# A gated delta rule in chunks of 64 tokens inside a fused decoder layer

**Trace summary.** One profiled execution on the slowest core, in us unless ns is written; L12 is line 12 of the kernel. 1 busy time (PEld: TensorE's weight loads), 2 busy tenths in 40 slices (PEclk: granted clock), 3 DMA queues, 4 the chain that ended last, 5 costly groups with the idle time before them and its releaser, 6 DMA issues. The chain is left out here.

```text
span 1112.0 us, 15416 instructions; the slowest of 8 cores (1090.5 to 1112.0 us)
## 1 busy us (share of the span) xinstructions
PE 928.9 (84%) x6106; PEld 782.5 (70%) x6106; DVE 562.9 (51%) x1140; ACT 406.2 (37%) x659; POOL 243.5 (22%) x136
## 2 busy tenths in 40 slices
PE   2789969999999276746988967998998469999997
PEld 2678858888888164524767946776787359999996
DVE  3647893663000155693694488577323446433432
ACT  6555323322211113423434342542542454333422
POOL 4324121321110111300200121120001013443341
PEclk9999989999999586876978876996999679999999
DMA  8323121223221886418326331620310757445511
GB/s 237 99 70 132 57 81 70 92 93 125 85 75 67 171 199 158 112 58 197 87 72 156 100 123 29 136 58 15 77 32 23 238 226 281 171 170 188 207 61 38
DMA packets 104167, 129.69 MB, mean 117 GB/s; under 512 B 55776, under 2 KB 79520, under 8 KB 99616
## 3 DMA queue, kind: packets, MB, share of 16 engines
q1 hardware_dynamic: 101072, 116.26, 35.8%
q10 hardware_dynamic: 3024, 12.45, 2.8%
HBM read 104.61 MB, written 24.08 MB: 116 GB/s over the span
## 5 line engine op out<-in xcount | busy, mean ns | idle before, releaser
L70 PE MATMUL proj_acc<-layer_h_hi,proj_w_hi 128*128 128x512 f32 (+2 forms) x456 | 167.8, 368 | 0.0
L71 PE MATMUL proj_acc<-layer_h_lo,proj_w_hi 128*128 128x512 f32 (+2 forms) x456 | 166.5, 365 | 0.0
L72 PE MATMUL proj_acc<-layer_h_hi,proj_w_lo 128*128 128x512 f32 (+2 forms) x456 | 166.3, 365 | 0.0
L276 POOL TENSOR_TENSOR proj_w_lo<-proj_w_raw,proj_w_hi 128x1024 fp32r<-128x1024 f32 x25 | 66.3, 2652 | 215.8 <-ACT proj_w_hi L294 215.6
L70 PE MATMUL out_bank<-out_h_hi,out_gu_hi 128*128 128x256 f32 x352 | 100.4, 285 | 3.7 <-POOL out_gu_lo L2126 3.7
L71 PE MATMUL out_bank<-out_h_lo,out_gu_hi 128*128 128x256 f32 x352 | 100.4, 285 | 0.0
L72 PE MATMUL out_bank<-out_h_hi,out_gu_lo 128*128 128x256 f32 x352 | 100.3, 285 | 0.0
L2121 POOL TENSOR_TENSOR out_w_lo<-out_w_raw,out_w_hi 128x1024 fp32r<-128x1024 f32 x22 | 73.8, 3358 | 111.0 <-ACT out_w_hi L2197 111.0
L72 PEld LDWEIGHTS proj_acc<-layer_h_hi,proj_w_lo 128*128 128x128 f32 x456 | 86.0, 189 | 13.2
L70 PEld LDWEIGHTS proj_acc<-layer_h_hi,proj_w_hi 128*128 128x128 f32 x456 | 86.1, 189 | 13.0
L71 PEld LDWEIGHTS proj_acc<-layer_h_lo,proj_w_hi 128*128 128x128 f32 x456 | 86.1, 189 | 12.9
(11 more groups left out here) (294 smaller groups left out, 1925.1 us busy)
## 6 DMA issues: line engine op xcount, KB each, us to landing
out_gu_raw<-in_w_gate_up SPq DMA_DIRECT2D x22, 1024.0 KB, 5.8
proj_w_raw<-in_w_in SPq DMA_DIRECT2D x26, 512.0 KB, 3.5
form_bc<-rows SPq DMA_DIRECT2D x16, 768.0 KB, 6.3
out_w_raw<-in_w_down SPq DMA_DIRECT2D x22, 512.0 KB, 3.4
turn_xt<-in_x SPq DMA_DIRECT2D x16, 512.0 KB, 4.2
proj<-proj_work ACTq DMA_DIRECT2D x6, 1024.0 KB, 4.3
form_kv<-proj SPq DMA_DIRECT2D x16, 384.0 KB, 4.9
at<-form_bc SPq DMA_DIRECT2D x16, 384.0 KB, 3.0
```

The costliest lines, as they stand in the source:

```text
L70: pe.matmul(out, w_hi, a_hi, start=start, stop=False)
L71: pe.matmul(out, w_hi, a_lo, start=False, stop=False)
L72: return pe.matmul(out, w_lo, a_hi, start=False, stop=stop)
L276: pool.tensor_tensor(w_lo[:, r % SPLIT, :], w_raw[:, r % RAW, :], w_hi[:, r % SPLIT, :].bitcast(F32), ALU.subtract).then_inc(lo_done, 1)
```

**Starting point.**

- median of 3 runs: 1115.83 us (1115.75 to 1116.24)
- the profiled execution: 1113.81 us
- its slowest core, on which all rows are read: span 1112.0 us; the others 1090.5 and up
- TensorE matmuls: 928.9 us busy (84%), 6106
- TensorE weight loads: 782.5 us (70%)
- VectorE: 562.9 us (51%), 1140
- ScalarE: 406.2 us (37%), 659
- GpSimd: 243.5 us (22%), 136
- projection, mixers, rest: 363.0, 503.4, 245.6 us

**Reference program.**

```python
def chunked_gated_delta(q, k, v, g, beta):      # c = DN_CHUNK = 64
    gam = jnp.cumsum(g, axis=-1)
    decay = jnp.exp(jnp.where(causal, gam[..., :, None] - gam[..., None, :], NEG))
    kk = jnp.einsum("bhnid,bhnjd->bhnij", k, k)
    a_mat = jnp.where(strict, kk * beta[..., :, None] * decay, 0.0) + jnp.eye(c, dtype=f32)
    u = lax.linalg.triangular_solve(a_mat, v * beta[..., None], ...)
    w = lax.linalg.triangular_solve(a_mat, k * (beta * jnp.exp(gam))[..., None], ...)
    qk = jnp.einsum("bhnid,bhnjd->bhnij", q, k) * decay
    ...
    def step(state, inp):
        u_c, w_c, qk_c, qd_c, kd_c, gt_c = inp
        v_new = u_c - jnp.einsum("bhck,bhkv->bhcv", w_c, state)
        o_c = jnp.einsum("bhck,bhkv->bhcv", qd_c, state) + jnp.einsum("bhcs,bhsv->bhcv", qk_c, v_new)
        state = state * gt_c[..., None, None] + jnp.einsum("bhck,bhcv->bhkv", kd_c, v_new)
        return state, o_c
```

**Change tried.** A chunk is now 64 tokens, as in the reference, and a tile holds two. Within a tile nothing couples the halves any more: l, v and VectorE's two subtractions go, and u is one set of 12 products, which alternate between the two diagonal quadrants. Decays, kk and masked products are 64 columns wide instead of 128; kk becomes 12 products in four quadrants. The carry does two chunks one after the other: for each, w times the state in two banks (A and B), two subtractions on VectorE (`vn` A and B), the state's product, and one addition. The state is 64 columns wide, without the zero blocks. The slots of `dn_kd` go from 8 to 10. The broadcast of the rows is issued as two DMAs of half the partitions, and the totals of decays are kept for each chunk. The table of places has a PACE of 15, FAST of 15, APPLY of 112.4, CARRY of 128.7, and NSA_TO of 340.

In the projection the steps of the Conformer stand two positions later on each engine, the first four tiles of x are loaded ahead of the first weights, and ScalarE takes roots two tiles ahead instead of three.

```diff
-            between = {2: softplus, 7: decays, 9: cf_squares, 11: cf_root, 13: cf_out}
+            between = {2: softplus, 7: decays, 11: cf_squares, 13: cf_root, 15: cf_out}
...
             for t in range(NT):
-                if t + 3 < NT:
-                    root(t + 3)
+                if t + 2 < NT:
+                    root(t + 2)
                 take_turned(t)
+                if 1 <= t < 1 + EARLY:
+                    split(t - 1)
...
-            between = {1: small_by_token, 2: log_decay, 5: summed_decay, 8: decay_rows, 9: cf_center, 12: cf_scale}
+            between = {1: small_by_token, 2: log_decay, 5: summed_decay, 8: decay_rows, 11: cf_center, 14: cf_scale}
...
-            between = {2: turn_small, 5: sum_decays, 8: turn_decays, 9: cf_mean, 11: cf_variance}
+            between = {2: turn_small, 5: sum_decays, 8: turn_decays, 11: cf_mean, 13: cf_variance}
...
-        sp.dma_start(self.bc[:, b, :, :, :], sh.rows[:, t * DN_HEADS * P:(t + 1) * DN_HEADS * P]
-                     .rearrange("r (h t) -> r h t", t=P).partition_broadcast(P)).then_inc(self.bc_in[b], 16)
+        for c, own in enumerate(CHUNKS):
+            sp.dma_start(self.bc[own, b, :, :, :], sh.rows[c, :, t * DN_HEADS * CHUNK:(t + 1) * DN_HEADS * CHUNK]
+                         .rearrange("r (h i) -> r h i", i=CHUNK).partition_broadcast(CHUNK)).then_inc(self.bc_in[b], 16)
...
+                for own in CHUNKS:
+                    for G, rows in zip("AB", halves):
+                        other = sh.qn[rows, t - NT + OWN_TILES, m, own] if n else self.kn[rows, m, own]
+                        last = pe.matmul(self.bank.of(x + G, t)[own, m * CHUNK:(m + 1) * CHUNK], self.kn[rows, m, own], other,
+                                         start=True, stop=True)
+                        if m == 2 and own is CHUNKS[1]:
+                            last.then_inc(me.step(x + G), 1)
...
-        for h in range(DN_HEADS):
-            last = dve.tensor_scalar(E[:, h, :], E[:, h, :], sh.gates[:, t, 6 + h:7 + h], 0.0, ALU.subtract, ALU.min)
-        last.then_inc(me.step("diff"), 1)
+        dve.tensor_tensor(E, E, sh.gates[:, t, 6:12][:, :, None].to_broadcast([P, DN_HEADS, CHUNK]), ALU.subtract).then_inc(me.step("off"), 1)
+        dve.wait_ge(me.sem, me.after("off", t))
+        dve.tensor_scalar(E, E, 0.0, None, ALU.min).then_inc(me.step("diff"), 1)
...
-        self.pe = Steps(sc.sem("pe"), ["y x uA uB lA lB vA vB wt"] * NT)
-        self.v = Steps(sc.sem("dve"), ["xt rA rB"] * NT)
-        self.a = Steps(sc.sem("act"), ["y uA uB vA vB wt"] * NT)
+        self.pe = Steps(sc.sem("pe"), ["y x uA uB wt"] * NT)
+        self.v = Steps(sc.sem("dve"), ["xt"] * NT)
+        self.a = Steps(sc.sem("act"), ["y uA uB wt"] * NT)
...
-        for G in "AB":
-            products("u" + G, lambda h: sh.xt_pack[up, g % 2, i, h, :], lambda h: sh.bk[up, slot, :, h, :], up)
-        yield 8
-        for G in "AB":
-            pe.wait_ge(a.sem, a.after("u" + G, t))
-            products("l" + G, lambda h: self.AT[up, t % 2, h, half:P], lambda h: sh.UW[up, t % 2, :, h, :], low)
-        yield 10.5
-        for G in "AB":
-            pe.wait_ge(v.sem, v.after("r" + G, t))
-            products("v" + G, lambda h: sh.xt_pack[low, g % 2, i, h, :], lambda h: sh.bk[low, slot, :, h, :], low)
-        yield 13
-        pe.wait_ge(a.sem, a.after("vB", t))
+        for k, G in enumerate("AB"):
+            self.bank.take(pe, "u" + G, t)
+            for q in range(3):
+                h = 3 * k + q
+                for own in CHUNKS:
+                    last = pe.matmul(self.bank.of("u" + G, t)[own, q * P:(q + 1) * P], sh.xt_pack[own, g % 2, i, HX.index(h), :],
+                                     sh.bk[own, slot, :, h, :], start=True, stop=True)
+            last.then_inc(me.step("u" + G), 1)
+        yield 9
+        pe.wait_ge(a.sem, a.after("uB", t))
...
-        self.S, self.Sg = sb("S", [P, 3, P]), sb("Sg", [P, 3, P])
+        self.S, self.Sg = sb("S", [P, 3, DH]), sb("Sg", [P, 3, DH])
...
+        for c, own in enumerate(CHUNKS):
+            yield 5 * c
+            if c == 0:
+                pe.wait_ge(a.sem, a.after("wt", t))
+            self.state_in(pe, c, t)
+            for name in ("ws", "o1") if full else ("ws",):
+                for G in "AB":
+                    self.bank.take(pe, f"{name}{c}{G}", t)
+                for m in range(3):
+                    for G, rows in zip("AB", CHUNKS):
+                        lhs = sh.WT[rows, b, m, own] if name == "ws" else sh.qn[rows, n, m, own]
+                        last = pe.matmul(self.bank.of(f"{name}{c}{G}", t)[own, m * DH:(m + 1) * DH], lhs, self.S[rows, m, :],
+                                         start=True, stop=True)
+                        if m == 2:
+                            last.then_inc(me.step(f"{name}{c}{G}"), 1)
+                yield 5 * c + 1
+            yield 5 * c + 2
+            pe.wait_ge(v.sem, v.after(f"vn{c}B", t))
+            if full:
+                self.bank.take(pe, f"o2{c}", t)
+                for h in range(DN_HEADS):
+                    last = pe.matmul(self.bank.of(f"o2{c}", t)[own, h * DH:(h + 1) * DH], sh.QK[own, n, HX.index(h), :],
+                                     sh.UW[own, b, 0, h, :], start=True, stop=True)
+                last.then_inc(me.step(f"o2{c}"), 1)
+            self.bank.take(pe, f"sn{c}", t)
...
+                for r, rows in enumerate(CHUNKS):
+                    last = pe.matmul(self.bank.of(f"sn{c}", t)[rows, m * DH:(m + 1) * DH], sh.kd[own, t % sh.KD_SLOTS, m, rows],
+                                     sh.UW[own, b, 0, 2 * m + r, :], start=True, stop=True)
+            last.then_inc(me.step(f"sn{c}"), 1)
...
+            for r, G in enumerate("AB"):
+                dve.wait_ge(pe.sem, pe.after(f"ws{c}{G}", t))
+                dve.tensor_tensor(U[own, :, r, :], U[own, :, r, :], product(f"ws{c}{G}"), ALU.subtract).then_inc(me.step(f"vn{c}{G}"), 1)
...
+            dve.wait_ge(pe.sem, pe.after(f"sn{c}", t))
+            dve.wait_ge(p.sem, p.after(f"sg{c}", t))
+            dve.tensor_tensor(self.S[:, :, :], self.Sg[:, :, :], self.bank.of(f"sn{c}", t)[:, 0:3 * DH].rearrange("p (m d) -> p m d", d=DH),
+                              ALU.add).then_inc(me.step(f"sn{c}"), 1)
...
-        PACE, FORM_UNIT, APPLY_UNIT, CARRY_UNIT, NSA_AT, NSA_TO = 17.75, 1.4, 1.36, 0.9, 42, 390
+        PACE, FORM_UNIT, APPLY_UNIT, CARRY_UNIT, NSA_AT, NSA_TO = 15, 1.4, 1.36, 0.9, 42, 340
         VALUES_AT, VALUES, COMPRESS_AT, COMPRESS = 2, 44, 2, 32
-        FAST = 18
+        FAST = 15
         SOLVE = 11 * FORM_UNIT + 8
         APPLY = (DN_GROUP - 1) * FAST + SOLVE + 44
-        CARRY = APPLY + 16 * APPLY_UNIT
+        CARRY = APPLY + 12 * APPLY_UNIT
```

More of the change, by code:

```diff
@@ L1032, in tensor @@
             for m in range(3):
-                for G, rows in zip("AB", halves):
-                    other = sh.qn[rows, t - NT + OWN_TILES, m, :] if n else self.kn[rows, m, :]
-                    last = pe.matmul(self.bank.of(x + G, t)[:, m * P:(m + 1) * P], self.kn[rows, m, :], other, start=True, stop=True)
-                    if m == 2:
-                        last.then_inc(me.step(x + G), 1)
+                for own in CHUNKS:
[5 more added lines that the diff above has]
+                            last.then_inc(me.step(x + G), 1)
     def scalar(self, act, t):
@@ L1262, in tensor @@
         last.then_inc(me.step("x"), 1)
-        def products(name, weights, right, to):
-            self.bank.take(pe, name, t)
-            bank = self.bank.of(name, t)
-            for q in range(3):
-                h = 3 * "AB".index(name[1]) + q
-                last = pe.matmul(bank[to, q * P:(q + 1) * P], weights(HX.index(h)), right(h), start=True, stop=True)
-            last.then_inc(me.step(name), 1)
         yield 5.5
@@ L1294, in scalar @@
         me, pe, sh = self.a, self.pe, self.sh
-        half = P // 2
         yield 1.5
@@ L1375, in tensor @@
         full, n = sh.full[t], t - NT + OWN_TILES
-        yield 0
-        pe.wait_ge(a.sem, a.after("wt", t))
-        wait(pe, v.sem, v.before("sn", t))
-        for name in ("ws", "o1") if full else ("ws",):
-            self.bank.take(pe, name, t)
-            for m in range(3):
-                lhs = sh.WT[:, b, m, :] if name == "ws" else sh.qn[:, n, m, :]
-                last = pe.matmul(self.bank.of(name, t)[:, m * P:(m + 1) * P], lhs, self.S[:, m, :], start=True, stop=True)
-            last.then_inc(me.step(name), 1)
-            yield 1
@@ L1452, in vector @@
-        yield 3.8
-        dve.wait_ge(pe.sem, pe.after("sn", t))
-        dve.wait_ge(p.sem, p.after("sg", t))
-        for r in range(2):
-            at = slice(r * DH, (r + 1) * DH)
-            last = dve.tensor_tensor(self.S[at, :, at], self.Sg[at, :, at],
-                                     self.bank.of("sn", t)[at, 0:3 * P].rearrange(m3, m=3)[:, :, at], ALU.add)
-        last.then_inc(me.step("sn"), 1)
```

(2 more changed lines are left out.)

230 lines of the change are left out of this document (114 added, 116 removed).

**Outcome.** New time over old: 0.9686, so faster.

The changed kernel takes **1080.1 us** as the median of three runs (1078.6 to 1081.9), against 1115.8 before: the ratio of the two is **0.9686, interval 0.9659 to 0.9714**, or 35 us less. The profiled run took 1081.9 us.

What follows compares the result with a forecast made beforehand. TensorE was taken to bound projection and carries, VectorE the three solves, a chain the mixers' start. Terms -12 - 9 - 6 - 32 - 4 + 4 = -59 gave 1054.8 us profiled, 1057 median, range 1031 to 1085.

Steps and rivals of the forecast that it cites:

- A, the Conformer: Projection: TensorE's 10.96 us wait for VectorE's convolution goes, plus about 1 us for the clock: -12 us.
- B, the forms: Forms 0 to 3: table spacing falls from 18 to 15, three spacings give -9 us.
- C, first apply to first carry: Between first apply and first carry: shorter table distance and four hops gone, -6 us (0 to -9).
- D, the tiles outside the solves: Stage of carries: TensorE's cost falls 1.66 to 17.1 us a tile over 9.4 tiles; stage -32 us.
- D, "119.1 us stay" for the solves: Three solves in the stage of carries: VectorE's work hardly changes, so their 119.1 us stay.
- E: Coupling waits (7.5 us) go; the state product's 2.9 us wait for new values may come twice: -4 us.
- F: The end: the last carry has a second chunk, 4.5 places more: +4 us.
- the first: Rival: the mixers follow the table of places, -61 us with the tail, 1042 us in all; chance 0.20.
- The second: Rival: in the stage of carries no quadrant products run side by side, +25 us, 1082; chance 0.11.
- The third: Rival: u's two quadrants block each other in their common bank, u costs 2.90 us, +11, 1068; chance 0.08.
- The fourth: Rival: in the projection the Conformer's wait only moves, +12 us, 1069; chance 0.06.
- The fifth: Rival: the carry's chain takes over, subtractions queue behind solve steps and TensorE waits, 13 us each, 1135; chance 0.09.

Runs made afterwards that it cites:

- e4: The kernel before with only the Conformer's steps moved two positions later on all three engines: 1102.2 us, ratio 0.9905 to before.
- e8: The changed kernel with FAST, the spacing of the first three forms, back at 18 (APPLY and CARRY move 9 places with it): 1071.7 us, ratio 0.9581 to before.
- e1: The changed kernel with the table of places of before (PACE 17.75, FAST 18, NSA_TO 390, CARRY 16 units behind APPLY): 1067.9 us, ratio 0.9603 to before.
- e5: The changed kernel with the loads of the rows 1.5 units (2.1 places) sooner on SyncE's queue: 1070.7 us, ratio 0.9575 to before.
- e10: The changed kernel with the table of before, and each product of u issued twice: 1105 us, ratio 0.9736 to before.
- e11: The changed kernel with the table of before, and VectorE's product of keys and gates made three times: 1099 us, ratio 0.9685 to before.
- e9: The kernel before without the coupling of a tile's halves (l and VectorE's two subtractions out), table as before: 1114.9 us, ratio 0.9832 to before.
- e6: The changed kernel with all carries 1.5 places sooner, ahead of the second solve's first step: 1078.7 us, ratio 0.9637 to before.
- e7: The changed kernel with u's 12 products in threes per diagonal quadrant instead of alternating: 1082.2 us, ratio 0.9682 to before.

**Why the prediction was right in its range and too high in its gain.**

- **A, the Conformer** (-12): right. The wait is gone on all eight cores, and the steps alone are worth 12.5 us of barrier (e4). The barrier moved 9.6 us in the mean; the 2.9 us between are put down to the other edits of the projection, for which 0 with a bound of 1 had been set.
- **B, the forms** (-9): wrong. 69.6 us instead of 70.0. The step took one spacing, the 19.3 us between forms 2 and 3, for all three; in the mean of eight cores they are 27.6, 22.2 and 20.1 us, so the first two were never near the table's 18. With FAST 18 they took 73.6 us in e8 and 66.1 in e1, so the spacing alone does not set them. Moving the rows' loads in the queue (e5) gave 3.2 us; the rest of what holds the first two apart is open.
- **C, first apply to first carry** (-6): wrong. It took 19.9 us in the mean of eight cores instead of 21.2, so -1.3 (23.5 on core 5). The hops are gone; what came in their place is the wait of the second solve for its blocks, with VectorE's subtraction behind it and TensorE behind that (8.9 us on core 5). Under the old table the same work takes 17.9 us there, -3.3, about half of the term. The larger loss has no term in the sum: from form 3 to the first apply it took 74.8 us instead of 71.1 before and 64.7 in e1. SyncE's queue lies in that stretch, with the wait for the rows of tile 7.
- **D, the tiles outside the solves**: right as a mechanism, by e10 against e11, and its unit costs were too careful. u, kk, ws and sn together fell by 2.8 us a tile at full clock (6.7 to 3.9), where 2.06 had been forecast, or 1.66 with 0.40 for the switches. TensorE's busy time outside the solves fell from 18.0 to 14.6 us a tile, but the stage's only from 18.8 to 16.7, since waits and half clock grew.
- **D, "119.1 us stay" for the solves**: wrong, 131.8. This step had 28/15 instead of 28/17.75 tiles in each solve, but put what these tiles ask of VectorE, which sets the solves, at nothing. VectorE's busy time in them went from 108.9 to 114.6 us, and its share from 91% to 87%. Two effects stood against each other here: the new work alone takes 11 us out of the solves (119.6 to 108.2, e1), and the tighter table puts 22 in (to 130.6). The prediction named both directions as the place where it would be wrong most, and gave them no number.
- **E** (-4): the waits for the coupling are gone; the state product's wait for the new values, 2.9 us once before, is 8.9 us (the stall above) and 8.2 in two more on the slowest core. These 14.2 us more outweigh the 7.5 removed there, so on this core the sign was wrong. In the mean of eight cores TensorE's waits ahead of the state's product went from 4.5 to 11.7 us and the coupling's 7.0 are gone: nothing is left of the term.

```profile
PE mixer_bank L1404 <- DVE dn_bk L1118: 8.9, 1, 8.9
PE mixer_bank L1404 <- DVE dn_UW L1457: 8.2, 2, 5.0
```

- **F** (+4): nothing. 10.0 us of tail instead of 10.2, and the last carry's second chunk lies inside the carries.

Of the rivals, the first (the mixers follow the table, 1042) is refuted: e1 has the old table and is faster. The second gives 1082, almost the measured time, and is refuted too: u at 1.46 and kk at 0.51 show quadrants side by side. A time that agrees says nothing on the cause. The third, quadrants that block each other in a common bank, is refuted by u: both of its quadrants write the same bank. The Trainium skill's rule (TensorEngine Tiling (Array Packing), Gotcha 1: PSUM Pressure), that different row tiles cannot access the same bank at once, would have given 2.90 us. No such wait shows in this kernel: the measurement decides for 1.46. The fourth, the Conformer's wait only moves, is refuted by the barrier. The fifth, the carry's chain, was right in kind. Three waits of 3 to 9 us for the new values cost some of the gain, not all of it.

Where the gain went: removing the coupling is worth 19 us (e9), the Conformer's place 11 (e4), the whole new work in the old table 44 (ratio 0.9603). So some 15 us are left for decays, quadrants and state together; that is a remainder, and no run tries them alone. The new table costs 9 us of the 44 by the ratios and 12 by the times. In the means of the stages it lies for the most part ahead of the first carry: 3.5 us in the forms, 12.1 from there to the first carry, and 2.8 in the carries. About as much comes back when the rows' loads move ahead in the queue (e5, 9 us by the times). Why FAST 18 shortens the carries by 17 us is open.

**What to carry to other kernels.**

When a hand-made order is tightened, read the queue of the DMA engine first: a load that stood 12.6 places behind another stream's stores stood 1.6 behind them here, right where it had to wait, and moving the loads gave back 9 us, about a fifth of what the freed work gave. Then ask what the tighter order pushes into the stretches that another engine sets: here the three solves, where VectorE is the bound, grew by 22 us, which used up what the tighter spacing gave outside them, and a sum that kept them at 119 us could not see it. A term that is worked out from TensorE's time per tile held where TensorE was the bound (11 us for 13.5 outside the solves, e10 against e11). And an instruction seen waiting need not be the one to move: moving it (e6) gave nothing, moving the load three steps ahead of it gave 9 us.

**What the runs showed of the hardware.**

Products of 64 x 64 in all four quadrants run at once: 24 records of 64 columns take 0.51 us, 21 ns each, against 41 ns for the 12 of ws, which use two quadrants. Two diagonal quadrants that write one PSUM bank take 61 ns a record of 128 columns, half of the 121 of a single quadrant, and still 72 when three products of a quadrant follow each other (e7). The sn products, whose halves come from one row group, are as fast as those of ws, which come from two: 0.49 us for 12 records of either.
